# A weight-streaming block kernel: the last ff1 chunk ahead of ff2's chunk 5, shorter transfers at the end, and column halves as last pieces

### Which function is being tuned?

```python
# x (1, 1024, 1024), w_ff1 (1024, 4096), w_ff2 (4096, 1024), all float32
xn = rmsnorm(x, norm_mix_g[l])
proj = xn @ w_in[l]                    # columns h, gate_b, gate_c, v, 512 each
y_conv = gate_b * causal_conv3(gate_c * h)
y_pool = multiscale_causal_pool(v)     # windows 2, 4, 8, 16
x = x + concat(y_conv, y_pool) @ w_out[l]
xn = rmsnorm(x, norm_mlp_g[l])
hid = square(relu(xn @ w_ff1[l]))
x = x + hid @ w_ff2[l]
return rmsnorm(x, norm_final_g)
```

### What does the change do?

Four things change. The order of pieces: ff1's chunks 6 and 7 now stand together, followed by ff2's chunks 5, 6 and 7. The transfers: the last 40 blocks come in transfers of one piece, two blocks, where so far only the last eight did. The last two pieces: instead of one k-block of 512 columns each, they are 256 columns of two k-blocks each. The products of ff2's second half: the passes over high and low parts now alternate between the two quarters, and the low weights of the last pieces are used at the very end. The lags and one wait of VectorE follow the new order.

```diff
--- before.py
+++ after.py
@@ -31,7 +31,18 @@
 IN_COLUMN = {"h": 0, "b": CONV, "c": 2 * CONV, "v": 3 * CONV}
 
 
-Piece = namedtuple("Piece", "kind c n k0 nk")
+Piece = namedtuple("Piece", "kind c n k0 nk quarter", defaults=[None])
+
+
+def ff1_pieces(c):
+
+    size = 2 if c >= 2 else 4
+    return [Piece("ff1", c, 0, k0, size) for k0 in range(0, KB, size)]
+
+
+def ff2_pieces(c):
+
+    return [Piece("ff2", c, n, k0, 2) for n in range(NH) for k0 in range(0, JB, 2)]
 
 
 def pieces():
@@ -42,13 +53,13 @@
         out += [Piece(kind, 0, 0, 0, 4), Piece(kind, 0, 0, 4, 4)]
 
     out += [Piece("out", 0, n, k0, 4) for k0 in (4, 0) for n in range(NH)]
-    for c in range(CHUNKS):
-        size = 2 if c >= 2 else 4
-        out += [Piece("ff1", c, 0, k0, size) for k0 in range(0, KB, size)]
-        if c:
-            out += [Piece("ff2", c - 1, n, k0, 2) for n in range(NH) for k0 in range(0, JB, 2)]
-    out += [Piece("ff2", CHUNKS - 1, n, k0, 2) for n in range(NH) for k0 in (0, 2)][:-1]
-    out += [Piece("ff2", CHUNKS - 1, 1, 2, 1), Piece("ff2", CHUNKS - 1, 1, 3, 1)]
+    out += ff1_pieces(0)
+    for c in range(1, CHUNKS - 2):
+        out += ff1_pieces(c) + ff2_pieces(c - 1)
+    out += ff1_pieces(CHUNKS - 2) + ff1_pieces(CHUNKS - 1)
+    out += ff2_pieces(CHUNKS - 3) + ff2_pieces(CHUNKS - 2)
+
+    out += ff2_pieces(CHUNKS - 1)[:-1] + [Piece("ff2", CHUNKS - 1, 1, 2, 1, quarter) for quarter in range(2)]
     return out
 
 
@@ -69,6 +80,7 @@
 
 
 TRANSFER_BLOCKS = 4
+SHORT_TRANSFERS = 5 * KB
 
 
 def transfers():
@@ -76,7 +88,7 @@
     out = [range(n, n + 1) for n in range(B_END + 1)]
     first = B_END + 1
     while first < len(PIECES):
-        size = TRANSFER_BLOCKS if BLOCKS - START[first] > 2 * TRANSFER_BLOCKS else PIECES[first].nk
+        size = TRANSFER_BLOCKS if BLOCKS - START[first] > SHORT_TRANSFERS else PIECES[first].nk
         end = first + 1
         while START[end] - START[first] < size:
             end += 1
@@ -91,10 +103,10 @@
 
 LAST_PIECES = range(FF2_END[CHUNKS - 1][0] + 1, len(PIECES))
 
-RELU_LAG = [2] + [4] * (CHUNKS - 2) + [3]
-TRANSPOSE_LAG = [1] + [4] * (CHUNKS - 2)
-HIDDEN_HI_LAG = [5] + [9] * (CHUNKS - 3) + [8, 4]
-HIDDEN_LO_LAG = [4] + [9] * (CHUNKS - 3) + [8, 4]
+RELU_LAG = [2] + [4] * (CHUNKS - 1)
+TRANSPOSE_LAG = [1] + [4] * (CHUNKS - 2) + [5]
+HIDDEN_HI_LAG = [5] + [9] * (CHUNKS - 2) + [7]
+HIDDEN_LO_LAG = [4] + [9] * (CHUNKS - 2) + [7]
 
 
 
@@ -568,7 +580,7 @@
 
             for n in range(V_END + 1, len(PIECES)):
                 split_lo(n)
-                if n == FF1_END[CHUNKS - 2] + 6:
+                if n == FF1_END[CHUNKS - 1] + 6:
                     dve.wait_ge(inv_mean_ready, 2)
                     dve.wait_ge(piece_done, FF2_END[CHUNKS - 3][1] + 1)
                     nc.vector.scalar_tensor_tensor(x[:, wide(1)], psum[BANK_FF2[1]][:, :], inv_mean[:, 2:3],
@@ -743,7 +755,7 @@
                 p = PIECES[n]
                 first, last = first_last(p)
 
-                fresh = n == 0 or p.kind == "out" or p.kind == "ff1" and p.c == 0 or p.kind == "ff2" and p.n == 0 and p.c < CHUNKS - 1
+                fresh = n == 0 or p.kind == "out" or p.kind == "ff1" and p.c == 0 or p.kind == "ff2" and p.n == 0 and p.c not in (CHUNKS - 3, CHUNKS - 1)
                 passes = ["hi hi", "hi lo", "lo hi"] if fresh else ["hi hi", "lo hi", "hi lo"]
                 pe.wait_ge(w_hi_ready, n + 1)
                 for i in range(3 * p.nk):
@@ -761,28 +773,44 @@
                                             stop=last and i == 3 * p.nk - 1)
                 return done
 
-            def quarter_of(n, q):
+            def quarter_pass(n, q, step):
 
                 p = PIECES[n]
-                pe.wait_ge(w_hi_ready, n + 1)
-                for i in range(3 * p.nk):
-                    kk, step = i % p.nk, i // p.nk
-                    if step == 2 and kk == 0:
-                        wait_lo(n)
-                    at = split_block(n, kk, q * QUARTER, QUARTER)
-                    done = nc.tensor.matmul(psum[BANK_LAST[q]][:, 0:QUARTER], block_of(p, kk)[step == 1],
-                                            (w_lo if step == 2 else w_hi)[:, at],
-                                            start=p.c == CHUNKS - 2 and p.k0 == 0 and i == 0,
-                                            stop=p.c == CHUNKS - 1 and p.k0 + p.nk == JB and i == 3 * p.nk - 1)
+                blocks = 2 if p.quarter is not None else p.nk
+                if step == "hi lo":
+                    wait_lo(n)
+                else:
+                    pe.wait_ge(w_hi_ready, n + 1)
+                activations, weights = step.split()
+                for kk in range(blocks):
+                    at = split_block(n, 0, kk * QUARTER, QUARTER) if p.quarter is not None else split_block(n, kk, q * QUARTER, QUARTER)
+                    done = nc.tensor.matmul(psum[BANK_LAST[q]][:, 0:QUARTER], block_of(p, kk)[activations == "lo"],
+                                            (w_lo if weights == "lo" else w_hi)[:, at],
+                                            start=p.c == CHUNKS - 2 and p.k0 == 0 and kk == 0 and step == "hi hi",
+                                            stop=p.quarter == q and kk == blocks - 1 and step == "hi lo")
                 return done
 
+            def quarters_of(n):
+
+                for step in ("hi hi", "lo hi", "hi lo"):
+                    for q in range(len(QUARTERS)):
+                        done = quarter_pass(n, q, step)
+                return done
+
             def last_products():
 
+                whole, first, second = LAST_PIECES
+                for step in ("hi hi", "lo hi"):
+                    for q in range(len(QUARTERS)):
+                        quarter_pass(whole, q, step)
+                for step in ("hi hi", "lo hi"):
+                    quarter_pass(first, 0, step)
                 for q in range(len(QUARTERS)):
-                    quarter_of(LAST_PIECES[0], q)
-                for q in range(len(QUARTERS)):
-                    quarter_of(LAST_PIECES[1], q)
-                    quarter_of(LAST_PIECES[2], q).then_inc(quarter_done, 1)
+                    quarter_pass(whole, q, "hi lo")
+                for step in ("hi hi", "lo hi"):
+                    quarter_pass(second, 1, step)
+                quarter_pass(first, 0, "hi lo").then_inc(quarter_done, 1)
+                quarter_pass(second, 1, "hi lo").then_inc(quarter_done, 1)
 
             def halo_products(n):
 
@@ -885,11 +913,7 @@
                 elif n == OUT_END[1] + 1:
                     products(n, lambda: transpose_stream(1), 6).then_inc(piece_done, 1)
                 elif p.kind == "ff2" and p.c == CHUNKS - 2 and p.n == 1:
-
-                    quarter_of(n, 0)
-                    if p.k0 == 0:
-                        transpose_hidden(CHUNKS - 1)
-                    quarter_of(n, 1).then_inc(piece_done, 1)
+                    quarters_of(n).then_inc(piece_done, 1)
                 elif n >= LAST_PIECES.start:
                     if n == LAST_PIECES.start:
                         last_products()
@@ -906,7 +930,7 @@
                     transpose_halo_gates()
                     pe.wait_ge(z_ready, 1)
                     transpose_blocks(BANK_Z, z_sb, z_transposed)
-                for c in range(CHUNKS - 1):
+                for c in range(CHUNKS):
                     if n == FF1_END[c] + TRANSPOSE_LAG[c]:
                         transpose_hidden(c)
 
@@ -947,6 +971,9 @@
             w, at = win, IN_COLUMN[p.kind]
         else:
             w, at = {"out": (wout, p.n * WIDE), "ff1": (ff1, p.c * WIDE), "ff2": (ff2, p.n * WIDE)}[p.kind]
+        if p.quarter is not None:
+            rows, at = slice((p.c * JB + p.k0) * P, (p.c * JB + p.k0 + 2) * P), at + p.quarter * QUARTER
+            return rows_by_partition(w[rows, at:at + QUARTER])
         return rows_by_partition(w[rows, at:at + WIDE])
 
     cols = np.concatenate([columns(norm_mix_g[0]), columns(norm_mlp_g[0]), columns(pool_scale[0]), columns(conv_w[0]),
```

### Where does the old version spend its time?

One profiled execution on the slowest core, in us unless ns is written; L12 is line 12 of the kernel. 1 busy time (PEld: TensorE's weight loads), 2 busy tenths in 40 slices (PEclk: granted clock), 3 DMA queues, 4 the chain that ended last, 5 costly groups with the idle time before them and its releaser, 6 DMA issues.

```text
span 160.5 us, 2604 instructions; the slowest of 8 cores (159.1 to 160.5 us)
## 1 busy us (share of the span) xinstructions
PE 150.6 (94%) x712; PEld 124.3 (77%) x712; DVE 128.0 (80%) x151; ACT 117.8 (73%) x152; POOL 9.7 (6%) x25
## 2 busy tenths in 40 slices
PE   6995999999999999999999999999999999999940
PEld 6964888788878888788888888888888888879830
DVE  0666627778897989999996996989878888987962
ACT  3467609769999929598968959798868768968531
POOL 4371004000000000000000000000000000000030
PEclk9997899999999999999999999999999999999996
DMA  4999999999999999999999999999999999992003
GB/s 132 245 292 317 339 313 339 349 323 343 343 335 331 347 339 355 331 335 341 339 317 323 325 306 343 335 355 319 347 355 347 321 355 347 342 319 75 0 0 131
DMA packets 8333, 47.94 MB, mean 299 GB/s; under 512 B 960, under 2 KB 1216, under 8 KB 3456
## 3 DMA queue, kind: packets, MB, share of 16 engines
q1 hardware_dynamic: 8176, 47.52, 88.7%
q10 hardware_dynamic: 144, 0.26, 0.4%
HBM read 47.25 MB, written 0.52 MB: 298 GB/s over the span
## 4 chain that ended last, share of the span: by engine, by line
PE 65%; DMA 18%; DVE 5%; issue 5%; ACT 3%; SPq 1%; DVEq 0%; ACTq 0%
PE bank L760 50%; DMA raw<-weights 18%; DVE w_lo L510 4%; PE bank L773 4%; PE bank L792 3%; PE bank L795 3%; ACT w_hi L393 3%; PE bank L801 2%; PE bank L829 1%; PE bank L826 1%; PE bank L837 1%; PE bank L857 1%; PE bank L873 1%; SPq L312 1%; PE bank L846 0%
## 5 line engine op out<-in xcount | busy, mean ns | idle before, releaser
L510 DVE TENSOR_TENSOR w_lo<-raw,w_hi 128x1024 fp32r<-128x1024 f32 (+2 forms) x78 | 104.0, 1371 | 17.1 <-ACT w_hi L393 16.1
L393 ACT ACTIVATE w_hi<-raw 128x1024 fp32r<-128x1024 f32 (+2 forms) x78 | 87.4, 1161 | 15.2 <-DMA raw<-weights 12.9
L760 PE MATMUL bank<-w_hi,xt_hi 128*128 128x512 f32 x96 | 30.3, 409 | 1.8 <-ACT w_hi L393 1.8
L760 PE MATMUL bank<-w_lo,xt_hi 128*128 128x512 f32 x96 | 29.5, 399 | 0.1
L760 PE MATMUL bank<-w_hi,xt_lo 128*128 128x512 f32 x96 | 29.0, 396 | 0.0
L760 PE MATMUL bank<-w_lo,left_hi 128*128 128x512 f32 x72 | 22.0, 393 | 0.2 <-DVE w_lo L510 0.2
L760 PEld LDWEIGHTS bank<-w_lo,xt_hi 128*128 128x128 f32 x96 | 18.1, 192 | 5.0 <-issue 1.4
L760 PE MATMUL bank<-w_hi,left_lo 128*128 128x512 f32 x72 | 21.7, 391 | 0.0
L760 PE MATMUL bank<-w_hi,left_hi 128*128 128x512 f32 x72 | 21.6, 390 | 0.0
L760 PEld LDWEIGHTS bank<-w_hi,xt_lo 128*128 128x128 f32 x96 | 18.3, 191 | 4.1
L760 PEld LDWEIGHTS bank<-w_hi,xt_hi 128*128 128x128 f32 x96 | 17.3, 190 | 5.2 <-issue 2.2
(11 more groups left out here) (100 smaller groups left out, 108.0 us busy)
## 6 DMA issues: line engine op xcount, KB each, us to landing
raw<-weights SPq DMA_DIRECT2D x38, 1024.0 KB, 19.3
raw<-weights SPq DMA_DIRECT2D x10, 512.0 KB, 12.8
raw<-weights SPq DMA_DIRECT2D x3, 256.0 KB, 19.4
raw<-head SPq DMA_DIRECT2D x1, 480.0 KB, 4.0
raw<-x_t_rest SPq DMA_DIRECT2D x1, 384.0 KB, 7.6
pool_map_head_sb<-pool_map_head SPq DMA_DIRECT2D x1, 288.0 KB, 17.3
out<-mixer SPq DMA_DIRECT2D x2, 128.0 KB, 2.0
out<-mixer ACTq DMA_DIRECT2D x1, 256.0 KB, 2.2
```

Source lines behind the costliest of these rows:

```text
L393: nc.scalar.activation(w_hi[:, in_split(n)], raw[:, in_raw(n, n + 1)], ACT.Copy).then_inc(w_hi_ready, 1)
L510: nc.vector.tensor_tensor(w_lo[:, in_split(n)], raw[:, in_raw(n, n + 1)], w_hi[:, in_split(n)].bitcast(F32), ALU.subtract).then_inc(w_lo_r ...
L760: done = nc.tensor.matmul(target(p), stationary, moving, start=first and i == 0, stop=last and i == 3 * p.nk - 1)
```

### What were the times without the change?

| what | value |
|---|---|
| time, median of 3 | 161.66 us (161.57 to 161.87) |
| the profiled execution: its time | 162.24 us |
| its span, slowest core (core 4) | 160.5 us |
| spans of the 8 cores | 159.1 to 160.5 us |
| PE busy | 150.6 us (94%) |
| DVE busy | 128.0 us (80%) |
| ACT busy | 117.8 us (73%) |
| chain of waits, shares | PE 65%, DMA 18%, DVE 5%, issue 5%, ACT 3% |
| DMA, mean | 299 GB/s |

### What was predicted before the run?

TensorE was taken to set the pace, so only its stillstands could be won: 161.66 - 1.05 (stillstands) + 0.25 (later end) = 160.86, rounded to 160.9 us, 8 times in 10 between 160.2 and 161.7.

### Faster or slower?

The edit saved 0.63% of the run time.

The changed kernel takes 160.82 us (median of four executions; before 161.75 us in the same session), a ratio of 0.9937 (95% interval 0.9918 to 0.9955). The profiled execution took 160.35 us, with spans of 157.9 to 158.6 us.

The account below looks back on a forecast made before the run.

Parts of the forecast that it names:

- TensorE sets the pace: Where the change acts, TensorE is busy 4.94 of 5 us after the weight stream's end; only its stillstands can be won.
- Smaller transfers or earlier landings shorten nothing by themselves: At the kernel's end, transfer size and landing time were claimed to gain nothing alone, as TensorE stays busy until about 154.2 us.
- The first standstill: TensorE's 0.61 us stillstand behind dense VectorE work with a 0.75 us addition, which the change moves behind piece 6.
- The second and third standstill: TensorE's 0.23 and 0.28 us stillstands in ff2's chunk 6, while the last chunk's hidden values are transposed and processed.
- 1.05 us come back: From 135 us on, about 1.05 of TensorE's 1.12 us of stillstands were expected back.
- 0.25 us more at the end: After the last product, the second addition starts about 0.25 us later: only two products (0.24 us) separate the halves.
- The way to a slower end: ScalarE and VectorE wait for chunk 7's transposition; with late landings, a new 1.5 us stillstand gives 162.3 us; slower: chance 0.13.

### Why was the prediction right in its number and which of its steps failed?

The prediction was 160.9 us; measured were 160.82 us beside 161.75 us, and in a later session 161.38 beside 162.42 us. The main cause of the gain is that the last 40 blocks land in transfers of two blocks instead of four: ScalarE can split a piece only when its transfer has ended, so the first piece of each pair is usable 1.2 to 1.8 us earlier. With this change alone the mean core's span fell by 0.67 us, of 0.77 us for the whole change; with it taken out of the changed kernel 0.62 us were lost again.

- **"TensorE sets the pace, so only its standstills can be won."** Right. From chunk 5's transposition to the last product, where the same products are done before and after, a core without a standstill takes 28.85 us. The kernel before took 29.4 to 31.2 us, the changed one 28.85 us in its first profile.
- **"Smaller transfers or earlier landings shorten nothing by themselves."** This step failed. The reason given was that TensorE was busy for 4.94 of 5 us after the stream had ended. But in the 30 us before the end it had no split pieces in store at times: before, it stood still near 130 us on four of eight cores (0.9 to 1.1 us each) and near 141 us on all, and with transfers of two blocks alone the first were gone and the second were down from 0.75 to 0.08 us in the mean.
- **"The first standstill, near 142 us, stands behind VectorE's dense stretch, in which one addition takes 0.75 us."** This failed as the thing that the change cures. VectorE was dense there, on the core read from 135.0 to 142.0 us. But with the new order, where the addition lies later, and four-block transfers, all eight cores still stood near 141 us (1.40 us in the mean); with the addition in its old place and two-block transfers, 0.08 us were left. The prediction did name the two-block landings at this place, without a share for them. In a session with a slower stream two-block transfers alone left 0.32 to 1.13 us there, so they do not always suffice.
- **"The second and third standstill come from chunk 7's hidden values, and the new order removes them."** Right. With short transfers alone, 0.63 us a core remained there; with the new order and four-block transfers none. (The changed kernel had 0.27 us left there in its later profile, for late weight pieces.) But the new order adds to the wait in front of ff2's chunk 6: chunk 7's relu and square now stand on ScalarE directly ahead of that piece's split (1.22 us), and chunk 6's hidden values are split behind it (0.62 and 0.30 us of waiting, behind a first wait of up to 0.95 us, on the cores that show it whole). With short transfers the landed piece lay 0.8 us in the mean until ScalarE took it up; before it was 0.14 us. That these two make the wait is read from the traces; no run moved either alone. So on top of short transfers the order was worth 0.18 us in one session and nothing measurable in another, not half a microsecond.
- **"1.05 us come back", from the 1.12 us of one core.** This was mis-sized twice. The mean core's weight loads stood still 1.81 us before, and the core lost 1.35 us by it. The core read was the slowest for another reason: from 10 to 20 us its granted clock was 0.83, with 3.4 us at half speed (the 1.2 GHz level) after TensorE had been busy 8.5 of the first 10 us, and the other seven cores had 1.00. It had one of the smaller sums of standstill; a core only 0.1 us shorter had 3.44 us. Nor does the change end all standstills in every execution: in a later profile the same stretch of products took 29.31 us in the mean, not 28.85 us. Too little standstill before and too little after met near the forecast: 1.05 - 0.25 = 0.80 us were forecast, and the mean core's span fell by 0.77 us in the later session, but by 1.39 us between the first two profiles. That the number fits so closely is luck.
- **"0.25 us more at the end."** Right in cause, too large by 0.10 us: from the last product's start to the scaling of the output it is 3.20 instead of 3.05 us. The two last additions now run together in 0.88 us, less than twice 0.48 us.
- **The way to a slower end**, in which ScalarE and VectorE wait for the transposition of chunk 7's hidden values and TensorE then for them, did not come: ScalarE did stand 1.2 us for it in the changed kernel, but TensorE had work until the values were there. The order's cost came at chunk 6.

### What carries over to other kernels?

Where a consumer has caught up with a saturated stream, the size of the transfer is a latency: shorten the transfers there, and look for consumers that take up two pieces in one go behind a wait for a landing. Read standstills on all cores and not on the slowest alone, with a ruler between two marks that the change leaves alone. After reordering, list what each engine now has to do directly ahead of a piece that is needed at once, the relu of another chunk as well as the small splits, since a stretch in which TensorE had a store hides the wait.

### What did the runs show of the hardware?

- Half the transfer size for the last 40 blocks slowed the stream little or not at all: 340 to 342 GB/s a core from 100 to 140 us after, 338 to 342 before, with 9,485 instead of 8,333 packets in the cores whose pages are shown. In the later session it was 333 to 343 GB/s in the three kernels with short transfers (means 338.5 to 339.8) and 338 to 341 in the one without (339.6).
- A transfer of 512 KB did not land faster by its size alone. In the changed kernel and those near it, the last 19 of them on each core took 13.4 to 21.3 us from issue to landing, the earliest as long as the 1,024 KB ones (19.0 us in the median); at the issues from 118 to 126 us, 20 blocks were under way instead of the 28.5 of the kernel before.
- In the session in which the stream ran about one per cent slower (331 to 338 GB/s from 20 to 60 us) every kernel stood still more. But the mean rate does not settle it: in one execution of the changed kernel two cores, both with 338 to 340 GB/s, took 28.85 us and 30.03 us from chunk 5's transposition to the last product. What else decides was not found.
- The same kernel before took 161.75 us, 162.42 us (medians) and 163.1 us or more in three sessions, the last two on different chips.
